# A hybrid encoder block on eight cores: a two-set opening loaded partly in fp32, branch projections by output block, and LayerNorm work moved across the half boundary

## What was changed

The opening now works on two sets of weights (channel blocks 0 and 1, then 2 and 3), kept in ring slots 0, 1 and 3, 4. Chunks 0 and 1 of set 0 and of `xT` are loaded by SyncE in fp32 into the T4 buffers and cast by DVE and ACT; all other pieces still come through GpSimd's queue. Set 0 runs over chunks 0 to 3, its partial sums are copied to SBUF, set 1 runs over all 8 chunks, then set 0 over chunks 4 to 7, where the partial sums are added. The B_A projections of four channel blocks follow, with the halo matmuls. In stage YZ the order for an output block is both token halves of one projection before the next projection, except for the last block, and a weight block is released when its second half is done. In F2 of pass 0 the second half takes its last 4 weight blocks, not 2, token tile by token tile, and `ln2_final` of tiles 0 to 3 is issued there; tiles 4 to 7 stay as tails of pass 1, one for each of channel blocks 1 to 4.

```diff
-N_WARM = 10
+N_WARM = 8
+LB_TURN = 4
-PIECES = ((0, 1), (1, 1), (2, 2), (4, 2), (6, 1), (7, 1))
+PIECES = ((0, 1), (1, 1), (2, 1), (3, 1), (4, 2), (6, 2))
+W_PIECES = (((0, 1), (1, 1), (2, 2), (4, 2), (6, 2)), ((0, 2), (2, 2), (4, 2), (6, 2)))
+N_STAGED = 2
...
         def prologue():
-            issued.update((0, 1, 2))
-            for c in range(len(PIECES)):
-                load_w0(c)
-                load_xT(0, c)
+            issued.update((0, 1, 3, 4))
+            for c in range(N_STAGED):
+                sw, sx = T4[2 * c], T4[2 * c + 1]
+                DMA(sp, sw.t[:, 0:512], w0_d[c * 128:(c + 1) * 128, :], sw.ld, writes=[sw.B])
+                DMA(sp, sx.t[:, 0:T], xT_d[c * 128:(c + 1) * 128, :], sx.ld, writes=[sx.B])
+            for kind, *a in (("w", 0, 2), ("x", 2), ("x", 3), ("w", 1, 0), ("w", 1, 1),
+                             ("x", 4), ("w", 1, 2), ("x", 5), ("w", 1, 3), ("w", 0, 3), ("w", 0, 4)):
+                if kind == "w":
+                    load_w0(*a)
+                else:
+                    load_xT(0, *a)
...
+            for c in range(N_STAGED):
+                sw, sx = T4[2 * c], T4[2 * c + 1]
+                OP(dve, lambda e, c=c, sw=sw: e.tensor_copy(out=ring[:, 0, c * 512:(c + 1) * 512], in_=sw.t[:, 0:512]), reads=[sw.B], writes=[w0B[0][c]])
+                for half, q in enumerate((dve, act)):
+                    hs = slice(half * 512, (half + 1) * 512)
+                    q.wait(deps([sx.B], []))
+                    if half:
+                        tok = q.run(lambda e, c=c, hs=hs, sx=sx: e.activation(out=xT[:, c, hs], in_=sx.t[:, hs], func=AF.Copy))
+                    else:
+                        tok = q.run(lambda e, c=c, hs=hs, sx=sx: e.tensor_copy(out=xT[:, c, hs], in_=sx.t[:, hs]))
+                    commit(tok, [sx.B], [])
+                    _merge(xTB[c].w, tok)
...
-            load_b0(0)
-            load_b0(1)
+            issue(5)
             DMA(pool, xhT[:], xh_d, sem_xh, writes=[xhTB])
-            for i in range(3, NS):
+            for i in (2, 6, 7):
                 issue(i)
...
+        def first_groups():
...
+            def part(s, gi, kcs, first, last):
                 j, half, kind = groups[gi]
+                return [mm(ps[:, gi, :], sets[s][kc // 4][:, kc % 4, kind * 256 + j * 128:kind * 256 + (j + 1) * 128],
+                           xT[:, kc, half * 512:(half + 1) * 512], kc == first, kc == last) for kc in kcs]
+            for kc, wp in ((0, 0), (1, 1), (2, 2)):
                 fns = []
+                for gi in range(8):
+                    fns += part(0, gi, [kc], 0, 3)
+                PEG(fns, reads=[w0B[0][wp], xTB[kc]], writes=bankB)
+            for gi in range(8):
+                PEG(part(0, gi, [3], 0, 3), reads=[w0B[0][2], xTB[3]], writes=[bankB[gi]])
+                if gi % 2 == 0:
+                    OP(act, lambda e, gi=gi: e.activation(out=par[gi], in_=ps[:, gi, :], func=AF.Copy), reads=[bankB[gi]], writes=[parB[gi]])
+                else:
+                    OP(dve, lambda e, gi=gi: e.tensor_copy(out=par[gi], in_=ps[:, gi, :]), reads=[bankB[gi]], writes=[parB[gi]])
+            for gi in range(8):
+                PEG(part(1, gi, [0, 1], 0, 7), reads=[w0B[1][0], xTB[0], xTB[1]], writes=[bankB[gi]])
...
+            for gi in range(8):
+                j, half, kind = groups[gi]
+                PEG(part(0, gi, [4, 5, 6, 7], 4, 7), reads=[w0B[0][3], w0B[0][4], xTB[4], xTB[5]], writes=[bankB[gi]])
...
+            WBs = [blk(2), blk(5)]
+            order = [(ca, half) for ca in (2, 3, 0, 1) for half in range(2)]
...
+                if n == 3:
+                    for slot in (0, 1, 3, 4):
+                        _merge(slotB[slot].r, (pe.sem, pe.cnt))
+                    for i in (0, 1, 3, 4, 5):
+                        release(i)
             release(2)
...
         def side_work(st, ca, slot):
...
-            if ca < 4:
-                if slot in (0, 2) and pending_tails:
+            if ca < 5:
+                if 1 <= ca and slot == 2 and pending_tails:
                     pending_tails.pop(0)()
...
         def stage_YZ(st):
...
+                def unit(oc, js):
+                    for half in range(2):
+                        branch("ya", half, ..., 12)
+                    if last_j:
+                        release(ipa0)
+                        release(ipa1)
+                    for half in range(2):
+                        branch("ga", half, ..., 8)
+                        gate("ga", half, CV_BGA, "ya")
+                    if last_j:
+                        release(iga)
+                    for half in range(2):
+                        branch("yb", half, ..., 8)
+                    if last_j:
+                        release(ipb)
+                    for half in range(2):
+                        branch("gb", half, ..., 8)
+                        gate("gb", half, CV_BGB, "yb")
+                        z_out(half)
+                    if last_j:
+                        release(igb)
...
         def stage_F2(st, b1):
...
-                lb = LB_END if last and h == 1 else LB_MID
+                lb = LB_MID if h == 0 else LB_END if last else LB_TURN
...
                     f2_drain(tt, h, None, split)
                     if split and tt:
                         ln2_final(st, tt - 1, 1, True)
+                    elif h == 1 and tt % 2:
+                        ln2_final(st, tt // 2)
...
-                for tt in range(8):
+                for tt in range(4, 8):
                     pending_tails.append(lambda st=st, tt=tt: ln2_final(st, tt))
```

More of the change, by code:

```diff
@@ L342, in build_program @@
         xTB = [Buf() for _ in PIECES]
[L343 to L346, removed]
+        w0B = [[Buf() for _ in p] for p in W_PIECES]
+        w0_sem = [[[semaphore(f"w0_{s}_{i}"), 0] for i in range(len(p))] for s, p in enumerate(W_PIECES)]
+        parB = [Buf() for _ in range(8)]
         junk2 = sb("junk2", [128, 8], F32)
-        hxB = Buf()
+        hxB = [Buf() for _ in range(12)]
+        hyB = [Buf() for _ in range(12)]
         warmB = Buf()
@@ L422, in load_xT, with load_w0 @@
             DMA(pool, xT[:, k0:k0 + n, :].rearrange("p k n -> p (k n)"), xT_d[r0:r0 + n * 128, :].rearrange("(p k) n -> p (k n)", k=n), xT_sem[c], writes=wr)
-        def load_w0(c):
-            k0, n = PIECES[c]
+        def load_w0(s, c):
+            k0, n = W_PIECES[s][c]
             o = (k0 % 4) * 512
-            DMA(pool, ring[:, k0 // 4, o:o + n * 512], w0_d[k0 * 128:(k0 + n) * 128, :].rearrange("(p k) n -> p (k n)", k=n), w0_sem[c], writes=[w0B[c]])
-        def load_b0(j):
-            DMA(pool, ring[:, 2, j * 1024:(j + 1) * 1024], wb0_d[j * 128:(j + 1) * 128, :], wb0_sem[j], writes=[wb0B[j]])
+            r0 = s * 1024 + k0 * 128
+            DMA(pool, ring[:, 3 * s + k0 // 4, o:o + n * 512], w0_d[r0:r0 + n * 128, :].rearrange("(p k) n -> p (k n)", k=n), w0_sem[s][c], writes=[w0B[s][c]])
         def load_big(i):
@@ L457, in setup_Cc @@
         def setup_Cc():
[L458 to L461, removed]
+            wsf, bsr = GV[6], GV[7]
+            DMA(sp, wsf.t, wsT_d, rq_ld[6], writes=[wsf.B])
+            DMA(sp, bsr.t, bs_d.broadcast_to([128, 1024]), rq_ld[7], writes=[bsr.B])
             def compute():
@@ L509, in xh_mm @@
             return mm(ps[:, bx, o:o + 4], W[:, kc % 4, cols], xhT[:, kc * 4:kc * 4 + 4], kc == 0, kc == 7)
[L511 to L515, removed]
+        def first_groups():
+            sets = [[ring[:, 3 * s + i, :].rearrange("p (k n) -> p k n", k=4) for i in range(2)] for s in range(2)]
+            hcs = [parts(t4()) for _ in range(4)]
+            cvs = [GV[4 + (ca + 2) % 4] for ca in range(4)]
+            par = [rq[i // 2][:, (i % 2) * 512:(i % 2 + 1) * 512] for i in range(8)]
@@ L527, in first_group @@
+            for gi in range(8):
+                PEG(part(1, gi, [0, 1], 0, 7), reads=[w0B[1][0], xTB[0], xTB[1]], writes=[bankB[gi]])
+            for wp, kcs, xp in ((1, (2, 3), (2, 3)), (2, (4, 5), (4,))):
+                fns = []
+                for kc in kcs:
                     for gi in range(8):
-                        fns += part(gi, [kc])
-                PEG(fns, reads=[w0B[c], xTB[c]], writes=bankB)
-            k0, n = PIECES[-1]
+                        fns += part(1, gi, [kc], 0, 7)
+                PEG(fns, reads=[w0B[1][wp]] + [xTB[i] for i in xp], writes=bankB)
@@ L531, in first_group @@
             for gi in range(8):
                 j, half, kind = groups[gi]
-                PEG(part(gi, range(k0, k0 + n)), reads=[w0B[-1], xTB[-1]], writes=[bankB[gi]])
+                PEG(part(1, gi, [6, 7], 0, 7), reads=[w0B[1][3], xTB[5]], writes=[bankB[gi]])
                 if kind:
-                    ch_out(gi - 1, gi, half, hcs[j])
-            WB = ring[:, 2, :].rearrange("p (j k n) -> p j k n", j=2, k=8)
-            plan_b = ((0, 0, 0, None), (0, 1, 1, 0), (1, 0, 6, 1), (1, 1, 7, None))
@@ L538, in first_group @@
-            for j, half, bbk, hj in plan_b:
```

(125 more changed lines are left out.)

39 lines of the change are left out of this document (9 added, 30 removed).

## What the kernel has to compute

```python
p = jnp.einsum('bsd,dn->bsn', x, w_in[l])        # 1024 -> 8704, columns B_A C_A H_A U_B V_B GATE_A GATE_B
b_a, c_a, h_a, u_b, v_b = ...                    # column slices of p: 3 x 1536, 2 x 1024
gates = jax.nn.sigmoid(p[:, :, OFF_GA:N_PROJ] + b_gate[l])
g_a, g_b = gates[:, :, :D_MODEL], gates[:, :, D_MODEL:]
a = b_a * _centred_depthwise_conv(c_a * h_a, conv_w[l])      # width 3 along the tokens
bb = _spatial_gate(jax.nn.gelu(u_b), jax.nn.gelu(v_b), ...)  # per 128-token chunk and head
y_a = jnp.einsum('bsc,cd->bsd', a, w_pa[l])
y_b = jnp.einsum('bsc,cd->bsd', bb, w_pb[l])
mix = jnp.einsum('bsd,de->bse', g_a * y_a + g_b * y_b, w_o[l])
x = _layernorm(ALPHA * x + mix, ln1_g[l], ln1_b[l])
hid = jnp.square(jax.nn.relu(jnp.einsum('bsd,df->bsf', x, w_ff1[l])))
ffn = jnp.einsum('bsf,fd->bsd', hid, w_ff2[l])
x = _layernorm(ALPHA * x + ffn, ln2_g[l], ln2_b[l])
```

## Where the time went without the edit

| what | value |
|---|---|
| time, median of 3 runs | 1152.09 us |
| profiled execution: its own time, its span | 1152.53 us, 1151.0 us on the slowest core |
| spans of the 8 cores | 1145.1 to 1151.0 us |
| TensorE (PE) busy | 1122.4 us, 98% of the span, 5390 matmuls |
| VectorE (DVE), ScalarE (ACT), GpSimd (POOL) busy | 515.5, 264.2, 129.8 us |
| chain of waits that ended last | PE 91%, DMA 6%, issue 1%, DVE 1% |
| DMA in the first 75 us | 160 GB/s on average, the 16 engines busy at 9 tenths or more in nearly every slice |
| granted TensorE clock, 10 to 20 us and 20 to 30 us | 0.81 and 0.85 of full speed; 1.00 in every later stretch that was read up to 1145 us |
| PE busy in 600 to 640 us (pass 0 to pass 1) | 37.13 of 40.00 us |
| one fp32 128x512 result copied or multiplied out of PSUM (L499 on ACT, L500 on DVE) | 598 ns, 690 ns |

### Profiler output for the unedited kernel

The page is one execution under the profiler, slowest core; times in us unless marked ns, Lnnn a source line. Parts: engine busy times, 40 slices in busy tenths (PEclk is TensorE's granted clock), DMA queues, the critical chain, the costliest instruction groups (busy, mean ns, idle before and its releaser), DMA issues.

```text
span 1151.0 us, 15184 instructions; the slowest of 8 cores (1145.1 to 1151.0 us)
## 1 busy us (share of the span) xinstructions
PE 1122.4 (98%) x5390; PEld 518.7 (45%) x5498; DVE 515.5 (45%) x729; ACT 264.2 (23%) x426; POOL 129.8 (11%) x250
## 2 busy tenths in 40 slices
PE   6999999999999999999999999999999999999997
PEld 2544444444444444444443444444444444444444
DVE  0555465322248443512188446552222764342347
ACT  0324322211124333100011343221111343330000
POOL 4012200000011010100120121000000101000000
PEclk8999999999999999999999999999999999999999
DMA  9985686355555574774437439553434717544312
GB/s 135 182 134 122 133 139 114 63 83 83 92 84 100 97 125 78 110 123 73 74 84 178 101 91 178 94 101 47 72 66 75 127 37 123 82 81 81 64 47 110
DMA packets 47641, 114.54 MB, mean 100 GB/s; under 512 B 20560, under 2 KB 21072, under 8 KB 47056
## 3 DMA queue, kind: packets, MB, share of 16 engines
q0 software_dynamic: 24624, 88.36, 46.9%
q1 hardware_dynamic: 22944, 25.21, 8.0%
HBM read 189.33 MB, written 8.39 MB: 172 GB/s over the span
## 4 chain that ended last, share of the span: by engine, by line
PE 91%; DMA 6%; issue 1%; DVE 1%; POOL 0%; ACT 0%; DVEq 0%; POOLq 0%; ACTq 0%
PE ps L261 91%; DMA ring<-wblk 4%; DMA regR<-xT 1%; DVE regQ L829 0%; POOL ring L144 0%; DVE st L848 0%; DVE regQ L846 0%; DVE regP L505 0%; DVE t L488 0%; DVE t L490 0%; POOL regR L144 0%; DVE regQ L834 0%; ACT t L484 0%; DVE t L500 0%; DVEq L923 0%
## 5 line engine op out<-in xcount | busy, mean ns | idle before, releaser
L261 PE MATMUL ps<-regR,ring 128*128 128x512 bf16 x2879 | 656.9, 380 | 15.6 <-DMA regR<-xT 7.1
L261 PEld LDWEIGHTS ps<-regR,ring 128*128 128x128 bf16 x2944 | 285.9, 98 | 355.6 <-issue 22.8
L261 PE MATMUL ps<-ring,regP 128*128 128x512 bf16 (+1 forms) x1036 | 220.4, 373 | 1.1
L144 POOL DMA_DIRECT2D ring<-wblk x145 | 77.5, 540 | 760.3 <-PE ps L261 757.5
L261 PEld LDWEIGHTS ps<-ring,regP 128*128 128x128 bf16 x1056 | 103.3, 98 | 118.0
L261 PE MATMUL ps<-regP,ring 128*128 128x512 bf16 x628 | 147.3, 379 | 0.6
L796 DVE TENSOR_TENSOR regP<-t 128x512 bf16<-128x512 f32 x128 | 87.7, 691 | 117.1 <-ACT t L795 117.1
L795 ACT ACTIVATE t<-ps 128x512 f32<-128x512 f32 x128 | 75.9, 596 | 136.6 <-PE ps L261 125.0
L261 PEld LDWEIGHTS ps<-regP,ring 128*128 128x128 bf16 x640 | 62.6, 98 | 75.5
L846 DVE SCALAR_TENSOR_TENSOR regQ<-regQ,ps 128x512 f32<-128x512 f32 (+1 forms) x33 | 22.2, 671 | 132.3 <-PE ps L261 132.2
L499 ACT ACTIVATE t<-ps 128x512 f32<-128x512 f32 x48 | 28.2, 598 | 204.6 <-PE ps L261 195.9
(11 more groups left out here) (62 smaller groups left out, 551.9 us busy)
## 6 DMA issues: line engine op xcount, KB each, us to landing
ring<-wblk POOLq DMA_DIRECT2D x129, 512.0 KB, 7.5
bigW<-wbig POOLq DMA_DIRECT2D x4, 2048.0 KB, 22.1
regQ<-x SPq DMA_DIRECT2D x16, 512.0 KB, 4.9
y<-regQ SPq DMA_DIRECT2D x15, 512.0 KB, 3.4
ring<-wblk POOLq DMA_DIRECT2D x16, 384.0 KB, 10.0
regR<-xT POOLq DMA_DIRECT2D x8, 256.0 KB, 13.2
regR<-xT POOLq DMA_DIRECT2D x4, 512.0 KB, 14.0
t<-ln1g SPq DMA_DIRECT2D x2, 512.0 KB, 7.2
```

What stands on the lines that cost most here:

```text
L144: self.items.append(lambda e, out=out, in_=in_, sem=sem: e.dma_start(out=out, in_=in_, transpose=transpose).then_inc(sem, 16))
L261: return lambda e: e.matmul(out, lhsT=l, rhs=r, start=st, stop=sp_)
```

## Expected

TensorE was taken to bound the kernel, busy 98% of the span, with DMA bounding the opening. Gains of 2.5 + 2.4 + 2.7 = 7.6 us, less about half a microsecond, gave 1145 us, range 1139 to 1151.

## Timing with the edit

Faster: a run takes 0.59% less time than it did.

The changed kernel took 1145.93 us (median; 1145.65 to 1146.27) against 1153.0 us for the kernel before in the same comparison: a ratio of 0.9941, 95% interval 0.9931 to 0.9951. That is about 7 us, and all eight cores now lie close together. When both were run again, in another comparison, the gain was 5.6 us (1151.04 to 1145.43 us).

The account below looks back on a forecast made before the run.

Parts of the forecast that it names:

- the forecast's three terms: Whole kernel: opening 2.5 us, ring waits of the branch projections 2.4 us, turn between the passes 2.7 us; sum 7.6 us.
- the opening: Start of the kernel: two weight sets let the dense run start about 2.5 us sooner, at 14.5 us, without starving afterwards.
- half a microsecond had been taken off: After the opening: about half a microsecond deducted for a late weight block, with six ring blocks queued behind the 2 MB load.
- the turn between the passes: First channel blocks of pass 1: moving half the LN2 ends away removes PE's waits for DVE's L505, 2.7 us.
- waits of the branch projections for weight blocks of the ring: Branch projections: first weight blocks released 5.3 us earlier, so five ring waits of up to 0.8 us go, 2.4 us.
- strongest way to the other side: Opening: even DMA sharing lands chunk 1 at 18 us, channel 6's block several us late; costs 13 us, giving 1160 us.
- the slow phase: Opening: the dense run's first 23 matmuls took 350 ns each before; this slow-clock stretch was to stay about as long.

## Afterwards

### Why the prediction was right, and where it was not

The forecast was 1145 us, a gain of 7.1 us; 1145.93 us was measured, 7.1 us under the 1153.0 us of the kernel before in that comparison. When both were run again, in another comparison, the gain was 5.6 us (1151.04 to 1145.43 us). Two of the forecast's three terms had the right cause. The third, 2.5 us for the opening, was wrong. That the total came out all the same is luck: the two other terms were 1.5 us too small together, and half a microsecond had been taken off for a delay that did not come.

**Main cause, first half: the turn between the passes.** The prediction gave it 2.7 us from PE's waits for DVE's multiply behind the convolution. Measured: from the first FFN activation of pass 0 to the last C*H product (the convolution's input) of pass 1 all eight cores went from 391.1 us to 387.9 or 388.0, 3.1 to 3.2 us, and with this part alone the kernel took 1147.92 us against 1150.63. The mechanism: two LN2 tails of 2.6 us each in a channel block made DVE need 11.88 us for a block that PE does in 10.3. With one tail a block DVE follows PE at 10.36 us, and F2 had room for the other four.

**Main cause, second half: waits of the branch projections for weight blocks of the ring.** The prediction gave 2.4 us, the sum of the five waits in the profile. The cause was right and the size too small: the two stretches that hold the branch projections shrank by 2.0 + 1.4 = 3.4 us on the slowest core. Only the four cores whose stretches were longer gained, but the metric is the slowest core. With this part added to the turn the kernel took 1145.07 us, and every core did these stretches in 168 us. Comparing the stretch with that of a core that did not wait (168.4 and 168.1 us) would have given the 3.4 us ahead of time. The list of waits falls short because the profile lets a matmul last some 380 ns, while warm matmuls start every 214 ns, and counts the idle time from that end:

```profile
241.76 1.89 PE L261 MATMUL ps<-regP,ring 128*128 128x512 bf16 x8
244.12 1.89 PE L261 MATMUL ps<-regR,ring 128*128 128x512 bf16 x8 [0.47 <-DMA ring<-wblk]
```

The second group began 2.36 us behind the first in place of 1.73, so 0.63 us were lost where 0.47 are listed. At 0.16 us more a wait the five cost 3.2 us, and a sixth in these stretches, 0.2 us that the view lists as "issue", brings it to about 3.5. In the same way the two waits of the turn, 2.7 us listed, cost 3.0.

**The step that failed: the opening.** "I estimate that the dense run starts about 2.5 us sooner, at 14.5 us": it gave nothing. With the old opening put back the kernel took 1145.24 us, beside 1145.43 us for the whole change on the same chip. The dense run, PE's first long stretch without a wait, did start sooner, at 15.88 us in place of 17.00, but with 8 matmuls done in place of 16, and the 8 are worth 1.7 us. The reason is staged chunk 1 of xT, which landed at 15.1 us although it was issued at 2.45 us. The prediction named the fp32 bytes and the sharing with GpSimd's loads as the reason to expect no more than 2.5 us; it undervalued them. Its strongest way to the other side, chunk 1 as late as 18 us, came half true: the sharing was there, the late weight block that it feared behind it was not. Two runs show it. With the staging taken out and both chunks sent through GpSimd's casting queue, chunk 1 was used at 10.82 us, the dense run started at 14.79 us, near the 14.5 us of the forecast, and the kernel took 1141.97 us, beside 1145.07 us with the old opening in the same comparison. So the two weight sets are worth some 3 us, a little more than was expected of the whole opening, and the staging took it away. With staging kept but GpSimd's first load held until chunk 0 had landed, chunk 1 was cast at 9.51 us, so it was the competition that held it; that kernel took 1143.66 us, and GpSimd's own first piece then let PE go on only at 15.56 us on the slowest core. The doubled bytes of fp32 alone do not make it late: with the engines to itself the staged chunk was ready at 9.51 us, sooner than through the casting queue. How much they add when both queues are at work was not separated. That the two queues take turns is what the Trainium skill has in "DMA: Bandwidth & Descriptors", section "SWDGE vs HWDGE vs iDMA": the hardware and the software path feed different queues of each DMA engine, which serves them round-robin. The trace agrees: from 6.0 to 16.0 us GpSimd's queue moved 1.02 MB and SyncE's 1.01 MB, and chunk 1's weights and tokens were ready 3.8 us and then 3.4 us after the piece ahead of them when GpSimd's loads were in, and 0.9 us and 1.3 us after it in the run that held these back.

**The slow matmuls.** The prediction expected the slow phase to stay about as long, and it did: 430 ns a matmul from 15.9 to 20.95 us after, and from 17.0 to 22.9 us before. Before, PE had run two bursts of 8 at the fast pace (1.89 us each) and then stood for 3.47 us. After, its one burst, behind a pause of 3.30 us, had run slowly too (3.57 us), which cost nothing, since PE then waited 3.56 us for chunk 1. 512 columns in 430 ns are the 1.2 GHz level, in 214 ns the 2.4 GHz level. The Trainium skill, "TensorE: Matmul & The Clock Gate", section "Part 1: The HAM clock gate", says that the idle array falls to the lower level and activity releases it; these rows agree.

**A unit that was off.** The prediction took 220 ns for a warm matmul from 49 matmuls in 10.74 us. Some matmul records are missing from that trace (5390, beside 5498 weight loads); in the trace after 187 matmuls filled 40.00 us, 214 ns. It moved the opening's loss from 16.4 to 16.8 us and changed nothing else.

**What was taken off for a late ring block after the opening** (half a microsecond) was not needed: no ring wait is left on any core.

In the profiled executions the slowest span fell by 6.9 us: 3.2 us of turn, 3.4 us of ring waits, and 0.3 us behind the first FFN activation of pass 1, whose cause was not tried.

### What to carry to other kernels

Split the gain by marks that stand at the same point of the work, core by core: a part that helps only the slow cores counts in full in the metric, and a part that gives nothing can hide behind a good total. Work of a second engine that runs in a steady loop beside TensorE should be counted per period (here 11.9 us of DVE for 10.3 us of PE), and what is over belongs where the other engine has room. Loading urgent data through a second queue does not put it ahead: here the two queues moved 1.02 and 1.01 MB side by side, and the urgent chunk landed at 15.1 us in place of 9.5. It also doubles its bytes if it gives up a cast on the way.

### What the runs showed of the hardware that was not expected

- The granted clock of a stretch does not show every slow matmul. On the slowest core of the changed kernel 10 to 20 us reads 1.00 while the loads of weights, and so the matmuls, are 0.43 us apart:

```profile
10.00:20.00 10.00, 6.45 (x16) 2.04 (x15) 0.85 (x2) 0.63 (x1) 1.52 (x6) 1.00 1.04 194
```

  The spacing of the weight loads is the safer reading.
- In the held-back run GpSimd's first pair of loads took from 7.84 us to 15.56 us until PE could use it. From 8.8 to 11.2 us the DMA engines moved next to nothing (0 to 74 GB/s in each slice), although GpSimd's first loads had been issued by then; why they began so late was not tried.
- Cores with the same program and the same work differed by 6 us before: up to 3.5 us lay in the branch projections, the rest in the opening, which ended between 192.9 and 195.4 us. The four long cores, 1, 2, 4 and 6, are one of each pair 0-1, 2-3, 4-5 and 6-7, and this is no accident: in each of 21 executions of the kernel before, one core of every such pair was 1.1 to 8.3 us longer than the other, mostly 3 to 4 us, and which one it was changed from execution to execution. The run with the turn alone had the same split (2.5 to 5.4 us). With the new order of the branch projections too, the cores of a pair were 0.0 to 2.5 us apart in all six executions of the changed kernel. Something that the two cores of a pair share would fit; it was not tried.
